# Queries split per block into their own buffers, gates projected first, compressed attention moved inside the attention loop

## What was changed

- The chunk of the gates is loaded and multiplied ahead of the queries' chunks. The sigmoid is computed as 0.5 + 0.5 tanh(x/2).
- Each query block is split straight out of PSUM, into buffers `q0` and `q1` of its own: two ScalarE copies of 64 rows, two VectorE operations of 64 rows. `qT` is gone.
- The compressed attention is cut into steps placed at fixed items of the loop: its scores ahead of and inside item 0, its softmax at items 1 to 4, its transposes at 3 and 7, its sums at 5 and 9. Its scores are now single products over 128 rows (high and low part together), formerly over 64 rows.
- A score product takes the keys of both branches at once and only the width that the token block needs: two products of 256 (b = 0) or 512 columns (b = 1) per item instead of four of 256.
- The split of one of the two `w_o` chunks that lay in the loop goes ahead of it, the other to later items. Three zero fills for the experts go from VectorE, behind the loop, to GpSimd.
- `Ssb`, `Psb` and `PTs` now lie in the space of `xTh` and `xTl`.

The diff, cut to its core:

```diff
+        probs = ExitStack()
+        Ssb = sb("Ssb", [P, 2, 2, S], where=probs)
+        Psb = sb("Psb", [P, 2, 2, S], where=probs)
+        PTs = sb("PTs", [P, 2, BANK], where=probs)
+        probs.close()
...
-        sc = sb("sc", [P, H, NC], where=at)
-        ec = sb("ec", [P, H, 32], where=at)
+        q1 = sb("q1", [P, KD, S], F32R, where=at)
+        qs = (q0, q1)
+        sc = sb("sc", [P, TB, H, NC], where=at)
+        ec = sb("ec", [P, TB, H, 32], where=at)
...
-        Ssb = sb("Ssb", [P, 2, 2, S], where=at)
-        Psb = sb("Psb", [P, 2, 2, S], where=at)
-        PTs = sb("PTs", [P, 2, BANK], where=at)
+        part_sum = sb("part_sum", [P, 2, BANK], where=at)
...
+        static.append(cols(w_q, D, 3 * H))
...
-        static.append(cols(w_q, D, 3 * H))
...
+            pool.wait_ge(pe_used, C_WO + 4)
+            nc.gpsimd.memset(hm[:, :, :], 0.0).then_inc(hm_done, HM0)
+            nc.gpsimd.memset(osb[:, :].bitcast(F32), 0.0)
+            nc.gpsimd.memset(osl[:, :].bitcast(F32), 0.0).then_inc(osb_done, OS0)
...
+            act.wait_ge(pe_used, C_QG + 1)
+            nc.scalar.activation(gtT[:, :], ps[0:3 * H, 3, 0:S], ACT.Tanh, scale=0.5).then_inc(gtT_done, 1)
...
-                nc.scalar.activation(qT[:, m, :], ps[:, 4 + m % 4, 0:S], ACT.Copy, scale=DH ** -0.5).then_inc(q_ev, 1)
+                for par in range(2):
+                    own = slice(64 * par, 64 * par + 64)
+                    nc.scalar.activation(qs[par][own, m, :], ps[own, 4 + m % 4, 0:S], ACT.Copy, scale=DH ** -0.5)\
+                        .then_inc(qh_done, 1)
...
-            act.wait_ge(pe_used, C_QG + 1)
-            nc.scalar.activation(gtT[:, :], ps[0:3 * H, 5, 0:S], ACT.Sigmoid).then_inc(gtT_done, 1)
-            for half in range(2):
-                for par in range(2):
-                    own = slice(64 * par, 64 * par + 64)
-                    nc.scalar.activation(qs[par][own, 4 * half:4 * half + 4, :],
-                                         qT[own, 4 * half:4 * half + 4, :], ACT.Copy).then_inc(qh_done, 1)
-            act.wait_ge(gt_ps, 1)
-            nc.scalar.activation(gt[:, :, :], ps[:, 5, 0:96].rearrange("p (t n) -> p t n", t=TB), ACT.Copy)\
-                .then_inc(gt_done, 1)
-            warm(ACT.Exp)
-            for b in range(TB):
+                if m == 4:
+                    warm(ACT.Exp)
+            def compressed_exp(b):
...
-                if b:
-                    act.wait_ge(ecT_ps, b)
-                nc.scalar.activation(ec[:, :, 0:NC], sc[:, :, :], ACT.Exp).then_inc(ec_exp, 1)
+                nc.scalar.activation(ec[:, b, :, 0:NC], sc[:, b, :, :], ACT.Exp).then_inc(ec_exp, 1)
+            def compressed_T(b):
...
-                nc.scalar.activation(ecT[:, :, :], ps[:, 4 + b, :].rearrange("p (a n) -> p a n", n=P), ACT.Copy)\
+                nc.scalar.activation(ecT[:, :, :], ps[:, 5, :].rearrange("p (a n) -> p a n", n=P), ACT.Copy)\
...
-                if n in (2, 4, 6, 8):
-                    half_hi(C_WO + 1 + (n - 2) // 4, (n // 2 - 1) % 2)
+                if n in (1, 2):
+                    compressed_exp(n - 1)
+                if n in (4, 8):
+                    compressed_T(n // 4 - 1)
+                if n in (10, 12):
+                    half_hi(C_WO + 2, n // 2 - 5)
...
-                nc.scalar.activation(xTh[:, 4 * g:4 * g + 4, P * t:P * t + P],
+                nc.scalar.activation(q0[:, 4 * g:4 * g + 4, P * t:P * t + P],
...
-            lo_to(C_Q + 4)
-            dve.wait_ge(w2_ps, 2)
-            dve.wait_ge(vcb_zero, 1)
-            for g in range(G):
-                for a in range(4):
-                    v.tensor_copy(vcb[32 * a:32 * a + NC, g, DH * a:DH * (a + 1)],
-                                  ps[0:NC, 1, DH * g:DH * (g + 1)]).then_inc(vcb_done, 1)
-            lo_to(C_QG + 2)
-            for half in range(2):
-                hs = slice(4 * half, 4 * half + 4)
+            for m in range(KD):
+                lo_to(C_Q + m // 2 + 3)
                 for par in range(2):
-                    dve.wait_ge(qh_done, 2 * half + par + 1)
+                    dve.wait_ge(qh_done, 2 * m + par + 1)
...
-                    v.tensor_tensor(qs[par][other, hs, :], qT[mine, hs, :], qs[par][mine, hs, :].bitcast(F32),
-                                    ALU.subtract).then_inc(ql_done, 1)
-            v.memset(ec[:, :, :], 0.0)
+                    v.scalar_tensor_tensor(qs[par][other, m, :], ps[mine, 4 + m % 4, 0:S], DH ** -0.5,
+                                           qs[par][mine, m, :].bitcast(F32), ALU.mult, ALU.subtract)\
+                        .then_inc(ql_done, 1)
+                if m == 2:
+                    dve.wait_ge(gt_ps, 1)
+                    v.tensor_scalar(gt[:, :, :], ps[:, 3, S:S + 96].rearrange("p (t n) -> p t n", t=TB), 0.5, 0.5,
+                                    ALU.mult, ALU.add).then_inc(gt_done, 1)
+                if m == 4:
+                    dve.wait_ge(w2_ps, 2)
+                    dve.wait_ge(vcb_zero, 1)
+                    for g in range(G):
+                        for a in range(4):
+                            v.tensor_copy(vcb[32 * a:32 * a + NC, g, DH * a:DH * (a + 1)],
+                                          ps[0:NC, 1, DH * g:DH * (g + 1)]).then_inc(vcb_done, 1)
+                    v.memset(ec[:, :, :, :], 0.0)
...
-            def compressed_softmax(b):
+            def compressed_logits(b):
...
-                for par in range(2):
-                    view = sc[:, :, :].rearrange("p (a two) c -> p a two c", two=2)[:, :, par, :]
-                    bias = cbias[:, b, :, :].rearrange("p (a two) c -> p a two c", two=2)[:, :, par, :]
-                    link(v.tensor_tensor(view, ps[:, 2 * b + par, 0:8 * NC].rearrange("p (a c) -> p a c", c=NC), bias, ALU.add))
-                link(v.tensor_reduce(mxc[:, :], sc[:, :, :], AX.X, ALU.max))
-                v.tensor_tensor(sc[:, :, :], sc[:, :, :], by_head(mxc[:, :], NC), ALU.subtract).then_inc(sc_done, 1)
+                link(v.tensor_tensor(sc[:, b, :, :], ps[:, 5 + 2 * b, 0:H * NC].rearrange("p (h c) -> p h c", c=NC),
+                                     cbias[:, b, :, :], ALU.add))
+                link(v.tensor_reduce(mxc[:, :], sc[:, b, :, :], AX.X, ALU.max))
+                v.tensor_tensor(sc[:, b, :, :], sc[:, b, :, :], by_head(mxc[:, :], NC), ALU.subtract)\
+                    .then_inc(sc_done, 1)
+            def compressed_mask(b):
...
-                v.tensor_tensor(ec[:, :, 0:NC], ec[:, :, 0:NC], keep, ALU.mult).then_inc(ec_done, 1)
+                v.tensor_tensor(ec[:, b, :, 0:NC], ec[:, b, :, 0:NC], keep, ALU.mult).then_inc(ec_done, 1)
...
-                link(v.tensor_reduce(rsc[:, :], ec[:, :, 0:NC], AX.X, ALU.add))
+                link(v.tensor_reduce(rsc[:, :], ec[:, b, :, 0:NC], AX.X, ALU.add))
...
-                                    ps[:, 6 - 2 * b + n, :].rearrange("p (h d) -> p h d", d=DH),
+                                    ps[:, 5 + 2 * n, :].rearrange("p (h d) -> p h d", d=DH),
...
-            compressed_softmax(0)
-            compressed_out(0)
-            compressed_softmax(1)
...
                 for br in range(2):
-                    last = v.tensor_tensor_reduce(Ssb[:, n % 2, br, 0:w], ps[:, n % 2, S * br:S * br + w],
+                    last = v.tensor_tensor_reduce(Ssb[:, n % 2, br, 0:w], ps[:, n % 2, w * br:w * br + w],
...
-                if n == 1:
-                    compressed_out(1)
+                if n in (1, 2):
+                    compressed_logits(n - 1)
+                if n in (3, 4):
+                    compressed_mask(n - 3)
...
+                if n in (6, 10):
+                    compressed_out(n // 4 - 1)
...
-                if n in (4, 6, 8, 10):
-                    half_lo(C_WO + 1 + (n - 4) // 4, (n // 2) % 2)
+                if n in (15, 16):
+                    half_lo(C_WO + 2, n - 15)
...
-            v.memset(osb[:, :].bitcast(F32), 0.0)
-            v.memset(osl[:, :].bitcast(F32), 0.0).then_inc(osb_done, OS0)
...
-            v.memset(hm[:, :, :], 0.0).then_inc(hm_done, HM0)
...
+            narrow_product(C_QG, ps[0:3 * H, 3, 0:S], N_MIX1).then_inc(pe_used, 1)
...
                     if blk >= 4:
-                        pe.wait_ge(q_ev, blk - 3)
-                    transposed_product(C_Q + n, m, ps[:, 4 + blk % 4, 0:S], None if blk else N_MIX1)\
-                        .then_inc(pe_used if m else q_ps, 1)
+                        pe.wait_ge(ql_done, 2 * (blk - 3))
+                    transposed_product(C_Q + n, m, ps[:, 4 + blk % 4, 0:S]).then_inc(pe_used if m else q_ps, 1)
                 if n == 0:
+                    pe.wait_ge(gtT_done, 1)
+                    for t in range(TB):
+                        last = nc.tensor.transpose(ps[:, 3, S + 48 * t:S + 48 * t + 48], gtT[:, P * t:P * t + P],
+                                                   ident[0:3 * H, 0:3 * H])
+                    last.then_inc(gt_ps, 1)
...
             def compressed_scores(b):
```

(86 more changed lines are left out.)

## The program it belongs to

```python
proj = xn @ w_q                                   # 1024 x (16 heads * 64 + 48 gates)
q = proj[..., :1024].reshape(B, S, G, R, Dh) * (Dh ** -0.5)
gates = jax.nn.sigmoid(proj[..., 1024:].reshape(B, S, 3, G, R))
s_c = jnp.einsum('bsgrd,bcgd->bgrsc', q, k_cmp) + bias_c        # 15 compressed blocks
p_c = masked_softmax(s_c, dist_c >= 0)
o_cmp = jnp.einsum('bgrsc,bcgd->bsgrd', p_c, v_cmp)
# o_s, o_w: softmax(q k^T + bias) v over the selected blocks, and over the window
o = gates[0] * o_cmp + gates[1] * o_s + gates[2] * o_w
return o.reshape(B, S, 1024) @ w_o
```

## Where the time went without the edit

| | us |
|---|---|
| time, median of 3 | 1592.92 |
| time of the profiled execution | 1594.33 |
| its span | 1592.5 |
| PE busy | 1535.8 (96%) |
| DVE busy | 1243.2 (78%) |
| ACT busy | 1032.4 (65%) |

### Its profile

The page is one execution under the profiler, slowest core; times in us unless marked ns, Lnnn a source line. Parts: engine busy times, 40 slices in busy tenths (PEclk is TensorE's granted clock), DMA queues, the critical chain, the costliest instruction groups (busy, mean ns, idle before and its releaser), DMA issues.

```text
span 1592.5 us, 21691 instructions
## 1 busy us (share of the span) xinstructions
PE 1535.8 (96%) x8115; PEld 1299.9 (82%) x8115; DVE 1243.2 (78%) x1120; ACT 1032.4 (65%) x970; POOL 25.3 (2%) x36
## 2 busy tenths in 40 slices
PE   7899999999879799999999999999999999999997
PEld 7889999889778688888888888888888888888876
DVE  6864544568376778898898898898888889889886
ACT  5744444466355367777777787776777777777774
POOL 1000000010000000000000000000000000000000
PEclk9999999989889899999999999999999999999999
DMA  9559855565310579999999999999999999999970
GB/s 302 199 129 222 290 185 185 159 214 165 106 54 2 191 265 371 356 348 374 367 342 367 367 347 362 367 347 359 370 348 354 375 347 352 379 348 348 379 286 27
DMA packets 209374, 448.23 MB, mean 281 GB/s; under 512 B 9307, under 2 KB 53691, under 8 KB 209324
## 3 DMA queue, kind: packets, MB, share of 16 engines
q1 hardware_dynamic: 204780, 431.41, 76.4%
q0 software_dynamic: 4112, 15.34, 4.1%
q10 hardware_dynamic: 432, 0.79, 0.2%
HBM read 442.26 MB, written 5.24 MB: 281 GB/s over the span
## 4 chain that ended last, share of the span: by engine, by line
PE 86%; DVE 6%; DMA 3%; ACT 2%; issue 1%; SPq 1%; DVEq 0%; ACTq 0%
PE ps L1572 23%; PE ps L1574 23%; PE ps L1573 23%; PE ps L1601 3%; PE ps L1603 3%; PE ps L1602 3%; DMA raw<-in_ffn_w_gu_dram 2%; DVE wlo L982 2%; PE ps L2061 2%; DMA raw<-in_rg_w_in_dram 1%; PE ps L1949 1%; ACT whi L589 1%; PE ps L1590 1%; PE ps L1924 1%; PE ps L2034 1%
## 5 line engine op out<-in xcount | busy, mean ns | idle before, releaser
L982 DVE TENSOR_TENSOR wlo<-raw,whi 128x2048 fp32r<-128x2048 f32 (+1 forms) x408 | 929.5, 2281 | 245.0 <-ACT whi L589 242.7
L589 ACT ACTIVATE whi<-raw 128x2048 fp32r<-128x2048 f32 (+1 forms) x408 | 778.2, 1909 | 359.4 <-PE ps L1574 257.3
L1572 PE MATMUL ps<-whi,xeh 128*128 128x512 f32 x896 | 359.1, 401 | 1.6 <-DVE xel L1444 1.6
L1574 PE MATMUL ps<-whi,xel 128*128 128x512 f32 x896 | 354.3, 395 | 0.0
L1573 PE MATMUL ps<-wlo,xeh 128*128 128x512 f32 x896 | 353.9, 395 | 0.0
L1574 PEld LDWEIGHTS ps<-whi,xel 128*128 128x128 f32 x896 | 168.5, 188 | 40.8
L1572 PEld LDWEIGHTS ps<-whi,xeh 128*128 128x128 f32 x896 | 168.4, 188 | 39.6 <-issue 1.8
L1573 PEld LDWEIGHTS ps<-wlo,xeh 128*128 128x128 f32 x896 | 168.6, 188 | 38.0
L1572 PE MATMUL ps<-whi,hth 128*128 128x512 f32 x448 | 178.5, 398 | 0.0
L1601 PE MATMUL ps<-xTh,whi 128*128 128x256 f32 x608 | 174.6, 287 | 3.7 <-ACT xrp L678 1.6
L1574 PE MATMUL ps<-whi,htl 128*128 128x512 f32 x448 | 177.2, 395 | 0.0
(11 more groups left out here) (305 smaller groups left out, 1482.3 us busy)
## 6 DMA issues: line engine op xcount, KB each, us to landing
raw<-in_moe_w_gu_dram SPq DMA_DIRECT2D x224, 1024.0 KB, 5.2
raw<-in_moe_w_down_dram SPq DMA_DIRECT2D x112, 1024.0 KB, 5.1
raw<-in_ffn_w_gu_dram SPq DMA_DIRECT2D x24, 1024.0 KB, 6.3
raw<-in_ffn_w_down_dram SPq DMA_DIRECT2D x12, 1024.0 KB, 5.0
raw<-in_rg_w_in_dram SPq DMA_DIRECT2D x8, 1024.0 KB, 13.1
raw<-in_ple_w_gate_dram SPq DMA_DIRECT2D x8, 1024.0 KB, 5.0
raw<-in_rg_w_out_dram SPq DMA_DIRECT2D x4, 1024.0 KB, 13.3
raw<-in_nsa_w_q_dram SPq DMA_DIRECT2D x4, 1024.0 KB, 5.3
```

The costliest lines, as they stand in the source:

```text
L589: nc.scalar.activation(whi[:, n % SPL, 0:width], raw[:, n % RAW, 0:width], ACT.Copy)\
L982: v.tensor_tensor(wlo[:, n % SPL, 0:width], raw[:, n % RAW, 0:width], whi[:, n % SPL, 0:width].bitcast(F32), ALU.subtract).then_inc(lo_don ...
L1572: mm(to, sh, mh_, start=start, stop=False)
L1574: return mm(to, sl, mh_, start=False, stop=stop)
```

## Expected

The prediction took the kernel, where the change acts, as bound by hand-overs, not an engine. Savings of 19.4, 3.5, 3.8, 1.5 and 1.8 us against 8 and 1.5 us returning gave -20.5 us, 1572.4 us; range 1566 to 1580, 8 in 10.

## On the chip

The kernel now needs 0.54% less time.

| | before | after |
|---|---|---|
| time, median | 1592.92 us | 1584.65 us (1583.62 to 1585.86) |
| ratio | | 0.9946, 95% interval 0.9934 to 0.9957 |
| span of the profiled execution | 1592.5 us | 1584.0 us |
| first score product of the loop starts | 441.76 | 420.75 |
| score of item 8 starts | 454.61 | 445.96 |

The kernel became 8.3 us faster, 0.5%; the forecast was 1572 us, between 1566 and 1580. The loop begins 21.0 us earlier. Of that lead 12.4 us are gone by the score of item 8, 0.9 us more by the output projection, and from there to the experts 0.4 us come back.

The account below looks back on a forecast made before the run.

Parts of the forecast that it names:

- the term of 8 us: Compressed attention work moved from the two opening stretches into the loop, none counted hidden: +8 us.
- At full clock: TensorE's work in the two opening stretches, 11.05 x 0.61 + 6.20 x 0.69 = 11 us, about 3 us gates and first scores.
- The earlier start: Ahead of the loop, nearly all of 20.9 us goes, less about 1.5 us for gate product and last block's split: -19.4 us.
- The joined score products: In the loop, sixteen items lose two 256-column products each, 0.12 us apart; items with 512 columns even: -3.8 us.
- The fills moved to GpSimd: Zero fills at the end of the chain leave VectorE: -1.8 us.
- half of the 7.1 us behind the start: In the 7.1 us after 441.9 us, the loop was estimated to stand for half, behind compressed attention: -3.5 us.
- two weight halves: Two of four weight halves leave the loop's chain, at 0.76 us each: -1.5 us.
- new stalls: Added stalls in the loop once compressed work enters it: +1.5 us.
- The strongest rival: Compressed steps in the loop stall TensorE as before, eight more copies delay query blocks: 1593 to 1597 us; same 0.03, slower 0.02.

## Looking back

### Why the prediction was wrong

The direction was right; the gain was 8.3 us of the 20.5 forecast, and the time, 1584.65 us, lies above the range of 1566 to 1580.

**The main cause: the compressed scores cost 11.2 us on TensorE, where at most 4 us had been counted.** Of the 21.0 us by which the loop starts earlier, 12.4 are lost between its first score and that of item 8, and this is what stands there. The step that failed is the term of 8 us for all compressed work that enters the loop. It was priced from the kernel before, where the scores took some 4 us (2.5 of the 8, with the factor of 0.61 that the forecast put on that stretch). In the changed kernel that work keeps TensorE busy for 18.4 us, in part at half clock: 11.2 for the scores, 1.7 for the transposes, 5.5 for the sums. For the change also made a product over 128 rows out of each product over 64 rows. Before, even and odd heads lay on separate halves of the array and ran side by side, two starting within 0.01 us and the next two 0.11 us later, 64 instructions in some 4 us. Over 128 rows they take 11.2 us, 4.4 and 6.8, and stand in TensorE's order behind the second and the third score of the loop and ahead of all that follows. With the scores over 64 rows again (the high parts of the queries alone) they took 5.6 us and the kernel 0.45%, 7.2 us, less, of which a part is the clock's, back at 1.0 some 10 us earlier there; with the scores of one head of sixteen, the others left out, it took 0.64%, 10.2 us, less. The Trainium skill, in "TensorEngine Tiling (Array Packing)", section "Key Properties", says that different tiles can load weights and multiply in parallel, and its table of theoretical speedup gives up to 2x for a dimension of at most 64; the traces here agree, with 0.06 us from start to start against 0.11 at the same clock.

**"At full clock" was assumed.** The forecast multiplied TensorE's busy time in the two opening stretches by the mean clock of each (0.61 and 0.69), idle time included, and so counted about 11 us of work at full clock. In the changed kernel the clock was 0.50 from about 425.5 to 446 us, much as it had been before from about 425.8 to 446, although TensorE was now busy for 92% of the time from 421.0 to 441.9: with the idle time gone the low clock stayed. It fell while the engine ran 15-column products back to back. So many of them are not needed for the fall, though: with the scores of one head only, four of these instructions instead of 64, the clock fell as well (0.63 in the two microseconds from 424, 0.50 behind them) and was back at about 435. With one product of 512 columns put in after every four of the 64 instructions it still fell; with four of them after every two, it stayed at 1.0 through the scores. The latter run, less its fillers, took 20.1 us from the first score to that of item 8 instead of 25.2, which puts the low clock's share at some 5 us, an estimate from two single traces; it overlaps the 7.2 us above: the products over 128 rows start 0.11 us apart at full clock and 0.21 at half. The Trainium skill, in "TensorE: Matmul & The Clock Gate", section "HAM oscillation — how this bites in real kernels", gives avoiding idle gaps as the rule; the traces here do not bear out gaps as the whole cause. In the kernel before, the clock fell at about 425.8 us with TensorE busy, ahead of the long wait (5.4 us, up to 431.6), and in the changed kernel it fell with no gap of more than 1.2 us ahead of it.

**The earlier start was right.** Forecast: nearly all of the 20.9 us ahead of the loop would go, 19.4 net of 1.5 us for the moved gate product and the split of the last block. Measured: the first score starts 21.0 us earlier. Those two cost nothing that shows ahead of it; the split of the last block is the wait of 1.2 us ahead of the compressed scores.

**The joined score products: forecast -3.8 us, measured none.** The term took 32 products saved at 0.12 us each, as if TensorE's issue set the pace. With four products put back the ratio was 0.9944 against 0.9946. By that price 1.9 us of them fall ahead of item 8 and 1.9 behind it. Behind it they are worth 1.0 us: TensorE waits there again and again for the row maximum from VectorE, 5.7 us in all against 5.0 with four products, so that part of what a shorter product saves lengthens a wait. Ahead of it they cost 1.4 us: in that pair of traces the clock came back at 446 us instead of about 439 with the extra columns.

**The fills moved to GpSimd: forecast -1.8 us, measured -0.4 us at most**, from the start of the output projection to the first expert product (52.4 us before, 52.0 after, 52.0 to 52.4 in the variants of the changed kernel). The fills were on the chain of waits, but of the two additions behind them the second began 17.1 us after the start of the output projection, and with the fills gone it waits for TensorE until 17.2 us: a step on the chain is worth its lead over the next one to arrive, not its length. This is read from the two traces alone; the fills were not put back by themselves. In the stretch up to the experts the clock was also at 0.50 for some 14 us before and some 10 us after, so that not even the 0.4 us need be the fills'.

**The sum.** Of the 12.2 us that are missing, the dearer compressed scores are 7.2 us by the run over 64 rows, the score products 3.8, the fills 1.4: 12.4. The start was 1.6 us better than forecast, so the terms that were not measured singly (half of the 7.1 us behind the start, two weight halves, new stalls, the rest of the compressed work) must be some 1.4 us worse in all; which of them is open.

**The strongest rival**, that TensorE's order would make every compressed step wait for VectorE and ScalarE as before, did not come true, though its terms come near the result: all 28.0 us of the two stretches back, less 7.1 us saved, is 1585.8 us, and its 1593 to 1597 needs 7 to 11 us more for the copies, which no row priced. That nearness is a coincidence, for its mechanism is absent: the one wait of TensorE at the compressed steps was 1.2 us, for the split of the last query block, and with fifteen of sixteen heads' scores gone the loop took 15.2 us instead of 25.2 up to item 8.

What stays open: what makes the clock fall at about 425 us, what the scores over 64 rows would gain with the clock held at 1.0, which was not run, and the exact split of the loss between rows and clock.

### What to carry to other kernels

Before work is priced into a new place, see whether the diff keeps its shape: a product that goes from 64 to 128 contracted rows may lose a neighbour that ran beside it, so its price is that of the new form, and small float32 products on the path deserve a look at how far apart they start. Filling idle time with narrow products need not bring the clock back; read the granted clock for what the engine ran and not only for its busy share. A term on the chain is worth the distance to the next release, which the same rows show.

### What the runs showed of the hardware

The granted clock went to 0.50, that is 1.2 GHz, with TensorE busy without a gap: with single 512-column products among the 15-column ones the engine was busy for all of the time from 424 to 442 us, and the clock was 0.50 from 426 to 446. With four instructions of 15 columns instead of 64 it fell too, and was back some 10 us earlier. Among dense products of 512 columns the 15-column products ran at 1.0 for over 30 us. And float32 products over separate halves of the rows ran side by side at both clocks: 32 instructions in 1.96 us at full clock, against 22 in 2.40 us over 128 rows, and at half clock 22 in 2 us against 11.
